# A four-layer streaming encoder on eight cores: block inputs kept twice, and transposed by DMAs instead of TensorE

## Chip, cores and metric

The kernel runs on the 8 NeuronCores of one Trainium2 chip, one program with no exchange between the cores. The metric is the device time of the slowest core in microseconds. Each core takes one half (4096 positions) of one of four sequences, with 144 positions of history ahead of it.

## The reference, cut to what matters

```python
for layer in range(4):
    if layer % 2 == 0:   # xa, ga, h, B, C, gb = split(x @ w_in), 6 x 1024 columns
        ya = per_group_linear(multi_scale_pool(xa)) * pool_scale * silu(ga)
        yb = B * causal_conv3(C * h) * silu(gb)
        y = concat([ya, yb]) @ w_out
    else:                # u, v, gc, a, b, gd = split(x @ w_in)
        v = layer_norm(v); sv = per_head(masked 128x128 mixing of v over positions)
        yc = u * sv * silu(gc)
        z = causal_conv31(a * sigmoid(b)); z = silu(layer_norm(z))
        yd = z * silu(gd)
        y = concat([yc, yd]) @ w_out
    x = layer_norm(alpha * x + y)
```

x is (4, 8192, 1024) in float32. All matmuls of the kernel run in bf16, and the residual stream stays in float32.

## The kernel before

**Stages.** Each layer l is cut into five stages s of 768, 896, 896, 768 and 768 positions (`STS`), and the stages run in the order of `seq`: all five of layer 0, then of layer 1, and so on, 20 in all. Layers 0 and 2 are even, 1 and 3 odd. Stage 0 of a layer also has a halo of earlier positions (`HX`: 144, 128, 64, 32). The layers hand on their outputs through DRAM, in float32: layer 0 and 2 write `xs_a`, layer 1 writes `xs_b`.

**The input of a stage.** The matmuls need the input channel-major: `xT[128 channels, 8, positions]` in bf16. The input is cut into subs of 128 positions (`in_subs`): 8 in the first stage of all, elsewhere 7 in stages 0 to 2 and 6 in stages 3 and 4, 133 in all. Stage 0 of layers 1, 2 and 3 begins with a sub of 128, 64 and 32 positions. For each sub, `T_load` (line 421) is a DMA on POOL's queue that reads float32 rows and casts them to bf16 into one of four slots of `xb16`. `T_sub` (line 427) transposes the slot by 8 matmuls against the identity (line 435) into one PSUM bank, and one copy brings them into xT: on ScalarE in odd layers (line 361, by `act`), on VectorE in even ones (line 442). The first four loads of the next stage are issued by `preload` in the middle of a stage, the others one by one as the slots come free (`t_one`, line 1165). In odd layers the positions are permuted within a sub, so that four interleaved phases lie apart (`rows`).

**Between two stages.** When the last unit of a stage is through, the program issues in this order: the weight load of `done_unit`, `R_load` of outputs 0 and 1 of the previous stage (float32 residual rows into `rbuf`, three slots, on SP's queue), the first four `T_sub`, and then:

- where the new stage is odd: one `out_early` if the previous stage was odd too (the first half of the output projection of output 0: 16 matmuls into two banks that stay held), then for each sub a `pre_odd_item` (line 839: 16 matmuls of 512 columns into two banks, a LayerNorm chain over VectorE and POOL, two evictions on ScalarE), with `T_sub` idx+2 and one step of the previous stage's `tail` (a chain on VectorE and ScalarE) between them, and then the outputs;
- where the new stage is even: the outputs at once, a `T_sub` behind each.

An output (`out_item`, line 602) is 32 matmuls of 512 columns (some of them done by `out_early`), residual, LayerNorm statistics on VectorE, a small power on POOL, a scaling on ScalarE, the addition of the bias on POOL (line 364, 128x1024) and a store from POOL's queue; in odd layers two background weight casts (`btick`) follow on the same queue. Outputs of odd layers are phase-major, so that some of them need two stores and two residual loads (`segs`).

**Order and waits.** Each engine has one in-order list. `finalize` (line 57) turns the reads and writes of each operation into semaphore waits, by keys: the input columns are `("xT", c)`, one key for each 128 columns (`xk`). Two operations that touch one key are ordered. DMAs on one channel name are ordered as well. Matmul results rotate over 8 PSUM banks (`nbank`), held ones left out:

```python
while S["ring"] % 8 in held:
    S["ring"] += 1
```

The weights of a unit (1 MB) rotate over three slots and come by SP's queue.

Of the kernel before, what the change touches and what calls it, by code (L numbers as in the profile page):

```python
# [8 lines left out]
BF16 = mybir.dt.bfloat16  # L9
# [3 lines left out]
D = 1024  # L13
# [179 lines left out]
def build_program():  # L193
    nc = bass.Bass("TRN2", target_bir_lowering=False)
    st = ExitStack()
    with st:
# [20 lines left out]
        wcol_d = dram("wcol", [2, 128, 32 * 36], F32, "ExternalInput")  # L217
        xs_a = dram("xs_a", [128 + NT, D], F32, "Internal")
        xs_b = dram("xs_b", [128 + NT, D], F32, "Internal")
        wu_s = dram("wu_s", [4, 12, 128, 4096], BF16, "Internal")  # L220
        wc_s = dram("wc_s", [2, 32, 128, 1152], BF16, "Internal")
        zd = dram("zd", [8, 128, 4, NB], BF16, "Internal")
# [191 lines left out]
        def hc(l, s):  # L414
            return HX[l] if s == 0 else 0
# [5 lines left out]
        def T_load(l, s, idx):  # L421
# [2 lines left out]
            sl = idx % 4  # L424
            dma(xb16[0:n, sl, :], rows(src, t0 + off, n, l % 2), xd(key, t0, n), [("xb16", sl)], "xin%d" % sl, eng="pool")

        def T_sub(l, s, idx):
            a, _ = STS[s]
            t0, n = in_subs(l, s)[idx]
            sl = idx % 4  # L430
            c0 = t0 - a + hc(l, s)
            b = nbank()
            pT = bank(b).bitcast(BF16)
            for j in range(8):
                P.op("pe", lambda e, j=j: e.transpose(out=pT[:, j * n:(j + 1) * n], in_=xb16[0:n, sl, j * 128:(j + 1) * 128], identity=ident[0:n, 0:n]),  # L435
                     reads=[("xb16", sl), "cid"], writes=[("ps", b)])
            i = pT[:, 0:8 * n].rearrange("p (j t) -> p j t", j=8)
            o = xT[:, :, c0:c0 + n]
            if l % 2 == 1:
                act(o, i, AF.Copy, [("ps", b)], xk(c0, c0 + n))  # L440
            else:
                P.op("dve", lambda e: e.tensor_copy(out=o, in_=i), reads=[("ps", b)], writes=xk(c0, c0 + n))
# [159 lines left out]
        def out_item(l, s, idx, rb):  # L602
            n, segs = out_subs(l, s)[idx]
            dst, dkey, doff = layer_out(l)
            c0 = sum(m[0] for m in out_subs(l, s)[:idx])
            slot = S["stat"] % 4
            S["stat"] += 1
            KQ = list(range(8, 16)) + [6, 7, 4, 5, 2, 3, 0, 1] if l % 2 == 0 else list(range(16))
            if idx in early_bs:
                bs = early_bs.pop(idx)  # L610
                ks = KQ[8:]
            else:
                bs = [nbank(), nbank()]
                ks = KQ
            out_mm(bs, n, c0, ks, KQ)
            held.difference_update(bs)
            for h in range(2):
                a_ = rbuf[0:n, rb, h * 512:(h + 1) * 512]
                stt(a_, a_, ALPHA, bank(bs[h])[0:n, 0:512], ALU.mult, ALU.add, [("r", rb, h), ("r", rb, 2), ("ps", bs[h])], [("r", rb, h)])
            ln_chain(slot, n, [rbuf[0:n, rb, 0:512], rbuf[0:n, rb, 512:1024]], [[("r", rb, 0)], [("r", rb, 1)]])  # L620
            rk = [("r", rb, 0), ("r", rb, 1), ("r", rb, 2)]
            r_ = rbuf[0:n, rb, :]
            stt(r_, r_, mvt[0:n, slot, 0:1], lng[0:n, :], ALU.add, ALU.mult, rk + [("mv", slot), "lng"], rk)
            act(r_, r_, AF.Copy, rk + [("rs", slot)], rk, scale=mvt[0:n, slot, 2:3])
            tt(r_, r_, lnb[0:n, :], ALU.add, rk + ["lnb"], rk, eng="pool")
            for i_, sg in enumerate(segs):
                dma(seg_rows(dst, doff, sg), rbuf[sg[0]:sg[0] + sg[1], rb, :], rk, seg_xd(dkey, sg), "st%d%d" % (rb, i_), eng="pool")

        def lcast_list(l):
            lst = []  # L630
# [490 lines left out]
        def preload():  # L1121
            k = state["k"] + 1
            if k < len(seq):
                l, s = seq[k]
                for idx in range(min(4, len(in_subs(l, s)))):
                    T_load(l, s, idx)

        for idx in range(4):
            T_load(0, 0, idx)
# [6 lines left out]
        for k in range(len(seq) + 1):  # L1136
            state["k"] = k
            prev = seq[k - 1] if k > 0 else None
            cur = seq[k] if k < len(seq) else None
            tail = state.get("tail", [])  # L1140
            state["tail"] = []
            outs = []
            if prev is not None:
                while wout0:
                    wout0.pop(0)()
                need([("woutl", prev[0], kq) for kq in range(16)])
                subs = out_subs(*prev)
                rbs = {}
                for idx in range(min(2, len(subs))):
                    rbs[idx] = R_load(prev[0], prev[1], idx)  # L1150

                def out_one(idx, prev=prev, subs=subs, rbs=rbs):
                    if idx + 2 < len(subs):
                        rbs[idx + 2] = R_load(prev[0], prev[1], idx + 2)
                    out_item(prev[0], prev[1], idx, rbs[idx])
                    if prev[0] % 2 == 1:
                        btick(2)

                outs = [(lambda idx=idx: out_one(idx)) for idx in range(len(subs))]
            if cur is not None:  # L1160
                l, s = cur
                subs_in = in_subs(l, s)
                ni = len(subs_in)

                def t_one(idx, l=l, s=s, ni=ni):
                    T_sub(l, s, idx)
                    if idx + 4 < ni:
                        T_load(l, s, idx + 4)

                if l % 2 == 1:  # L1170
                    (s0_, j0), (s1_, j1) = next_unit(), next_unit()
                    for idx in range(4):
                        t_one(idx)
                    if tail:
                        out_early(prev[0], prev[1], 0)
                        tail.pop(0)()
                    for idx in range(ni):
                        if 4 <= idx + 2 < ni:
                            t_one(idx + 2)
                        pre_odd_item(l, s, idx, (s0_, s1_))  # L1180
                        if tail:
                            tail.pop(0)()
                    done_unit(j0)
                    done_unit(j1)
                    while tail:
                        tail.pop(0)()
                    while outs:
                        outs.pop(0)()
                else:
                    nt = 0  # L1190
                    while nt < min(4, ni):
                        t_one(nt)
                        nt += 1
                    if k == 0:
                        stage_unit(1, [("xb16", 2)])
                        load_unit(1)
                        load_unit(2)
                    if tail:
                        for idx in range(2):
                            out_early(prev[0], prev[1], idx)  # L1200
                    while tail:
                        tail.pop(0)()
                    while outs or nt < ni:
                        if outs:
                            outs.pop(0)()
                        if nt < ni:
                            t_one(nt)
                            nt += 1
            else:
                for idx in range(3):  # L1210
                    out_early(prev[0], prev[1], idx)
                while tail:
                    tail.pop(0)()
                while outs:
                    outs.pop(0)()
            if cur is not None:
                l, s = cur
                if s == 0:
                    dma(lng[:], lng_d[l:l + 1, :].partition_broadcast(128), [], ["lng"], "k0")
                    dma(lnb[:], lnb_d[l:l + 1, :].partition_broadcast(128), [], ["lnb"], "k1")  # L1220
                    if l > 0:
                        urgent.extend(wout_list(l))
                if (l, s) == (0, 1):
                    bg.extend(fuse_loads(1) + lcast_list(1) + wc_items(0) + ga_list(2))
                if (l, s) == (1, 0):
                    bg.extend(lcast_list(2))
                if (l, s) == (2, 0):
                    bg.extend(lcast_list(3) + wc_items(1))
                left = 5 - s
                state["quota"] = -(-len(bg) // left)  # L1230
                state["pace"] = max(1, -(-state["quota"] // 12))
                if l % 2 == 0:
                    main_even(l, s)
                else:
                    state["tail"] = main_odd(l, s)
# [107 lines left out]
```

How the kernel before makes its waits and increments, by code:

```python
        def emit(engh, lst):  # L134
            for o in lst:
                for n, v in o.waits:
                    engh.wait_ge(sems[n], v)
                ins = o.fn(engh)
                if o.signal:
                    n, v = o.token
                    ins.then_inc(sems[n], 16 if o.chan is not None else 1)
# [17 lines left out]
        @block.sync  # L159
        def _(e):
            emit(e, per_eng["sp"])
            for n in sorted(sem_names):
                if n[0] == "c":
                    e.wait_ge(sems[n], counts[n])
```

## Time and profile before

| what | value |
|---|---|
| median of 2 runs | 4725.02 us (4410.29 and 5039.75) |
| the profiled execution | 4399.73 us |
| its span, slowest core | 4398.2 us (the eight cores 4386.2 to 4398.2) |
| mean granted clock of TensorE | 0.975 of full speed on that core |
| TensorE matmul busy | 94% |
| VectorE, ScalarE, GpSimd busy | 52%, 31%, 18% |
| DMA | 701.81 MB, mean 160 GB/s |

The profile is one execution, and the numbers of the argument are all of it. PE is TensorE's matmul row, PEld its weight loads, DVE VectorE, ACT ScalarE, POOL GpSimd, SPq the issuing of DMAs by SyncE. A matmul that follows another without a gap is counted busy for longer than the array needs for it, so differences between start times say more than the busy time.

### The profile page before, as it was taken

Reading aid. Unit: us, or ns where it says so; the run is one execution under the profiler, and the core shown is the slowest. Engines: PE = TensorE matmul, PEld = TensorE weight load, DVE = VectorE, ACT = ScalarE, POOL = GpSimd, SP = SyncE. Lnnn points to the kernel's source line nnn. Section 1 sums busy time; section 2 is a strip of 40 time slices with the busy share of each in tenths; the row PEclk is TensorE's granted clock in tenths of the full one; section 3 lists DMA queues with packets and bytes.
Section 4 is the critical chain, followed back from the end, with each engine's and each line's share of the span. In section 5 each row is a group of like instructions: output and inputs, shape, how many; then the busy total and the mean of one; then the engine's idle time right before and its main releaser. Section 6 shows DMA issues by size and latency. Waiting matters only on the chain.

```text
span 4398.2 us, 74712 instructions; the slowest of 8 cores (4386.2 to 4398.2 us)
## 1 busy us (share of the span) xinstructions
PE 4119.3 (94%) x24296; PEld 2318.4 (53%) x24416; DVE 2289.3 (52%) x3618; ACT 1359.0 (31%) x2430; POOL 792.7 (18%) x945
## 2 busy tenths in 40 slices
PE   6799999998988999999999999999998999999998
PEld 3345455554544546465645455555555464656564
DVE  3466564875252542626266564767733526262625
ACT  1223232233242423334322222222322333242423
POOL 3121212112013030302021212202020302011102
PEclk9899999999999999999999999999998999999999
DMA  9757665445859576474649445344447563737462
GB/s 244 186 155 142 157 150 146 153 154 127 223 130 208 155 156 195 138 203 139 201 133 183 122 131 142 126 144 147 136 153 194 156 188 110 209 117 207 135 203 86
DMA packets 388142, 701.81 MB, mean 160 GB/s; under 512 B 203138, under 2 KB 225026, under 8 KB 357044
## 3 DMA queue, kind: packets, MB, share of 16 engines
q1 hardware_dynamic: 288276, 538.73, 39.9%
q0 software_dynamic: 99488, 158.30, 18.6%
q8 instruction: 206, 3.38, 0.3%
q14 instruction: 172, 1.41, 0.1%
HBM read 652.78 MB, written 171.64 MB: 187 GB/s over the span
## 4 chain that ended last, share of the span: by engine, by line
PE 76%; DMA 13%; issue 3%; SPq 3%; DVE 3%; ACT 1%; POOL 1%; DVEq 0%; POOLq 0%; ACTq 0%
PE ps L355 75%; DMA xb<-xs_a 3%; DMA U<-wc_s 3%; SPq L380 3%; DVE U L364 1%; DMA wout_bf<-w_b 1%; DMA xb<-xin 1%; DMA xb<-xs_b 1%; PE ps L435 1%; DMA zd<-concat 1%; DMA rbuf<-xs_a 1%; ACT U L359 1%; DMA wu_s<-U 1%; DMA xs_b<-rbuf 1%; DMA rbuf<-w_out 1%
## 5 line engine op out<-in xcount | busy, mean ns | idle before, releaser
L355 PE MATMUL ps<-xT,wbuf 128*128 128x384 bf16 (+5 forms) x14208 | 2528.8, 340 | 49.3 <-ACT U L361 48.4
L355 PEld LDWEIGHTS ps<-xT,wbuf 128*128 128x128 bf16 x14208 | 1380.2, 98 | 1149.6 <-issue 69.2
L361 ACT ACTIVATE U<-ps 128x384 bf16<-128x384 f32 (+8 forms) x1200 | 603.1, 509 | 1324.4 <-PE ps L355 1187.9
L355 PE MATMUL ps<-wout_bf,concat 128*128 128x512 bf16 x4094 | 913.4, 381 | 20.5 <-DVE concat L364 11.9
L355 PEld LDWEIGHTS ps<-wout_bf,concat 128*128 128x128 bf16 (+1 forms) x4192 | 409.6, 98 | 507.7 <-issue 27.6
L364 DVE TENSOR_TENSOR U<-ps,U 128x448 bf16<-128x448 f32 (+3 forms) x480 | 283.4, 590 | 337.7 <-PE ps L355 291.8
L361 ACT ACTIVATE rbuf<-rbuf,mvt 128x1024 f32<-128x1024 f32 (+1 forms) x131 | 150.4, 1148 | 838.1 <-DVE rbuf L367 722.2
L355 PE MATMUL ps<-U 128*128 128x224 bf16 (+3 forms) x3040 | 314.8, 265 | 87.3 <-DMA U<-wc_s 68.8
L367 DVE SCALAR_TENSOR_TENSOR U<-ps,colp,Bias 128x224 f32<-128x224 f32 (+1 forms) x320 | 138.9, 434 | 460.9 <-PE ps L355 433.8
L364 POOL TENSOR_TENSOR rbuf<-rbuf,lnb 128x1024 f32<-128x1024 f32 (+1 forms) x131 | 308.0, 2351 | 264.0 <-ACT rbuf L361 244.8
L355 PEld LDWEIGHTS ps<-U 128*128 128x128 bf16 (+1 forms) x3040 | 289.8, 104 | 115.5 <-issue 105.0
L367 DVE SCALAR_TENSOR_TENSOR concat<-U,ps 128x384 bf16<-128x384 bf16 (+1 forms) x168 | 95.4, 569 | 487.9 <-PE ps L355 450.5
L367 DVE SCALAR_TENSOR_TENSOR rbuf<-rbuf,ps 128x512 f32<-128x512 f32 x262 | 177.1, 683 | 300.4 <-PE ps L355 228.1
L364 DVE TENSOR_TENSOR U<-U 128x896 f32<-128x896 f32 (+16 forms) x288 | 293.4, 1019 | 44.2 <-ACT U L361 21.0
L364 POOL TENSOR_TENSOR mvt<-mvt,smalls 128x1 f32<-128x1 f32 x196 | 128.3, 655 | 671.6 <-DVE mvt L371 668.4
L355 PE MATMUL ps<-wbuf,xT 128*128 128x512 bf16 x1018 | 237.6, 390 | 11.2 <-ACT xT L361 4.5
L359 ACT ACTIVATE U<-ps,colp 128x224 bf16<-128x224 f32 (+1 forms) x320 | 138.8, 434 | 314.2 <-PE ps L355 298.9
L367 DVE SCALAR_TENSOR_TENSOR U<-U,colp 128x896 f32<-128x896 bf16 (+2 forms) x160 | 175.1, 1094 | 106.8 <-ACT U L359 98.1
L380 POOL DMA_DIRECT2D xb<-xs_a x66 | 44.5, 681 | 991.4 <-PE ps L435 987.7
L364 DVE TENSOR_TENSOR concat<-U 128x448 bf16<-128x448 bf16 (+6 forms) x320 | 189.8, 594 | 42.3 <-DVE U L364 18.5
L359 ACT ACTIVATE U<-U,colp 128x768 bf16<-128x768 f32 (+4 forms) x160 | 171.6, 1073 | 50.2 <-DVE U L364 29.2
L367 DVE SCALAR_TENSOR_TENSOR rbuf<-rbuf,mvt,lng 128x1024 f32<-128x1024 f32 (+1 forms) x131 | 171.1, 1306 | 20.9 <-DVE mvt L371 13.9
(59 smaller groups left out, 1918.5 us busy)
## 6 DMA issues: line engine op xcount, KB each, us to landing
wbuf<-wu_s SPq DMA_DIRECT2D x232, 1024.0 KB, 6.2
U<-wc_s SPq DMA_DIRECT2D x320, 288.0 KB, 6.5
xs_a<-rbuf POOLq DMA_DIRECT2D x65, 512.0 KB, 3.0
wu_s<-w_o POOLq DMA_DIRECT2D x96, 256.0 KB, 9.5
rbuf<-xs_a SPq DMA_DIRECT2D x40, 512.0 KB, 6.8
wc_s<-U SPq DMA_DIRECT2D x64, 288.0 KB, 3.2
rbuf<-xin SPq DMA_DIRECT2D x33, 512.0 KB, 3.9
xb<-xs_a POOLq DMA_DIRECT2D x65, 256.0 KB, 15.0
```

What stands on the lines that cost most here:

```text
L355: P.op("pe", lambda e: e.matmul(o, lhsT=lhsT, rhs=rhs, start=start, stop=stop), reads=r, writes=w)
L359: P.op("act", lambda e: e.activation(out=o, in_=i, func=func, scale=scale, bias=bias), reads=r, writes=w)
L361: P.op("act", lambda e: e.activation(out=o, in_=i, func=func, scale=scale), reads=r, writes=w)
L364: P.op(eng, lambda e: e.tensor_tensor(out=o, in0=a, in1=b, op=op), reads=r, writes=w)
L367: P.op("dve", lambda e: e.scalar_tensor_tensor(out=o, in0=a, scalar=sc, in1=b, op0=op0, op1=op1), reads=r, writes=w)
L380: P.dma(lambda e: e.dma_start(out=o, in_=i), reads=r, writes=w, chan=chan, eng=eng)
L435: P.op("pe", lambda e, j=j: e.transpose(out=pT[:, j * n:(j + 1) * n], in_=xb16[0:n, sl, j * 128:(j + 1) * 128], identity=ident[0:n, 0:n]), ...
```

## The change

A second copy `xh` of every layer's input is kept in DRAM in bf16, already in the order of positions that the layer wants. For layers 1 to 3 it is written by a second store behind each output store (`H_store`, POOL's queue, casting). For layer 0 it is written from `xin`, DRAM to DRAM, by `H_cast` in `preload`. `T_sub` then is one transposing DMA on SP's queue from `xh` to `xT`. The first stage of all keeps the old way. Odd stages get a second `out_early`.

```diff
+        xh = dram("xh", [4, 256 + NT, D], BF16, "Internal")
...
+        def hk(l, t0, n):
+            return [("XH", l, c) for c in range((t0 + 256) // 16, (t0 + n + 256 + 15) // 16)]
+
+        def H_cast(s, idx):
+            t0, n = in_subs(0, s)[idx]
+            src, key, off = layer_in(0)
+            dma(xh[0, 256 + t0:256 + t0 + n, :], rows(src, t0 + off, n, 0), xd(key, t0, n), hk(0, t0, n), "xin%d" % (idx % 4), eng="pool")
+
+        def H_store(l, t0, n, seg, r_, rk, chan):
+            if l % 2 == 1:
+                o = xh[l, 256 + t0:256 + t0 + n, :].rearrange("(f b) d -> b f d", f=4)
+                k_ = hk(l, t0, n)
+            else:
+                o = seg_rows(xh[l], 256, seg)
+                k_ = [("XH", l, c, t0 % 4) for c in range((t0 + 256) // 16, (t0 + 4 * n + 256 + 12) // 16)]
+            dma(o, r_, rk, k_, chan, eng="pool")
+
         def T_sub(l, s, idx):
...
+            if (l, s) != (0, 0):
+                r = hk(l, t0, n)
+                if l == 2:
+                    r = [k_ + (f,) for k_ in r for f in range(4)]
+                o, i_ = xT[:, :, c0:c0 + n], xh[l, 256 + t0:256 + t0 + n, :]
+                done.update(xk(c0, c0 + n))
+                P.dma(lambda e: e.dma_start_transpose(out=o, in_=i_), reads=r, writes=xk(c0, c0 + n), chan="xt%d" % (idx % 4))
+                return
...
                 dma(seg_rows(dst, doff, sg), rbuf[sg[0]:sg[0] + sg[1], rb, :], rk, seg_xd(dkey, sg), "st%d%d" % (rb, i_), eng="pool")
+                if l < 3:
+                    H_store(l + 1, sg[2], sg[1], sg, rbuf[sg[0]:sg[0] + sg[1], rb, :], rk, "sh%d%d" % (rb, i_))
...
-                for idx in range(min(4, len(in_subs(l, s)))):
-                    T_load(l, s, idx)
+                if l == 0:
+                    for idx in range(len(in_subs(l, s))):
+                        H_cast(s, idx)
...
-                    if idx + 4 < ni:
+                    if (l, s) == (0, 0) and idx + 4 < ni:
                         T_load(l, s, idx + 4)
...
                         out_early(prev[0], prev[1], 0)
+                        out_early(prev[0], prev[1], 1)
                         tail.pop(0)()
```

## Rows read from the trace of the kernel before

**Rows 1.** The page's busy times of the engines.
```profile
PE 4119.3 (94%) x24296; PEld 2318.4 (53%) x24416; DVE 2289.3 (52%) x3618; ACT 1359.0 (31%) x2430; POOL 792.7 (18%) x945
```

**Rows 2.** Groups by line: busy us, mean ns | idle before, releasers.
```profile
L435 PE MATMUL ps<-cid_s,xb 128*128 128x128 bf16 (+1 forms) x1064 | 76.6, 227 | 93.4 <-DMA xb<-xs_a 52.8 <-DMA xb<-xin 35.5 <-DMA xb<-xs_b 5.1
...
L380 POOL DMA_DIRECT2D xs_b<-rbuf x46 | 26.7, 582 | 19.4 <-POOL rbuf L364 18.7 <-DVE mvt L371 0.6
```

**Rows 3.** Waits of PE, whole span: total us, times, longest.
```profile
PE ps L355 <- DMA U<-wc_s: 68.8, 32, 16.6
PE ps L435 <- DMA xb<-xs_a: 52.8, 10, 14.3
...
PE ps L355 <- ACT xT L361: 4.5, 6, 1.9
```

**Rows 4.** Waits of PE in the first 60 us (the first stage's own input).
```profile
PE ps L435 <- DMA xb<-xin: 31.7, 8, 11.2
```

**Rows 5.** Timeline of PE, from stage 2 to 3 of layer 1: start, us, what.
```profile
1524.07 1.95 PE L435 MATMUL ps<-cid_s,xb 128*128 128x128 bf16 x32
1526.08 3.40 PE L355 MATMUL ps<-wout_bf,concat 128*128 128x512 bf16 x15
1529.31 7.07 PE L355 MATMUL ps<-wbuf,xT 128*128 128x512 bf16 x32
1540.41 1.01 PE L435 MATMUL ps<-cid_s,xb 128*128 128x128 bf16 x8 [4.03 <-DMA xb<-xs_a]
1541.64 4.44 PE L355 MATMUL ps<-wbuf,xT 128*128 128x512 bf16 x15 [0.22 <-issue]
1545.91 0.61 PE L435 MATMUL ps<-cid_s,xb 128*128 128x128 bf16 x8
1546.36 3.62 PE L355 MATMUL ps<-wbuf,xT 128*128 128x512 bf16 x16
...
1561.68 38.58 PE L355 MATMUL ps<-wout_bf,concat 128*128 128x512 bf16 x174
```

**Rows 6.** The same stretch, POOL and ACT, first pre_odd_item.
```profile
1534.72 1.38 POOL L364 TENSOR_TENSOR mvt<-mvt,smalls 128x1 f32<-128x1 f32 x1 [7.52 <-DVE mvt L371]
...
1537.08 1.65 ACT L359 ACTIVATE U<-ps,mvt 128x512 bf16<-128x512 f32 x2 [4.70 <-POOL mvt L364]
```

**Rows 7.** The same stretch, SP's queue.
```profile
1493.32 31.69 SPq L380 DMA_DIRECT2D wbuf<-wu_s  x3
1525.23 2.25 SPq L380 DMA_DIRECT2D rbuf<-xs_a  x3
```

**Rows 8.** The page's DMA queues, and DMA issues: KB each, us to landing.
```profile
q1 hardware_dynamic: 288276, 538.73, 39.9%
...
wbuf<-wu_s SPq DMA_DIRECT2D x232, 1024.0 KB, 6.2
...
rbuf<-xs_a SPq DMA_DIRECT2D x40, 512.0 KB, 6.8
...
concat<-czd SPq DMA_DIRECT2D x40, 224.0 KB, 3.9
```

**Rows 9.** Timeline of PE, from stage 0 to 1 of layer 2.
```profile
2405.15 1.95 PE L435 MATMUL ps<-cid_s,xb 128*128 128x128 bf16 x32
...
2416.00 0.61 PE L435 MATMUL ps<-cid_s,xb 128*128 128x128 bf16 x8 [1.89 <-DMA xb<-xs_b]
...
2458.78 11.51 PE L355 MATMUL ps<-xT,wbuf 128*128 128x448 bf16 x60
```

**Rows 10.** Timeline of POOL in the outputs of a stage of layer 1.
```profile
1570.99 2.35 POOL L364 TENSOR_TENSOR rbuf<-rbuf,lnb 128x1024 f32<-128x1024 f32 x1 [2.10 <-ACT rbuf L361]
1573.91 0.62 POOL L380 DMA_DIRECT2D xs_b<-rbuf  x1 [0.57 <-POOL rbuf L364]
1574.53 1.09 POOL L380 DMA_DIRECT2D wu_s<-w_b  x2
1575.64 1.29 POOL L364 TENSOR_TENSOR mvt<-mvt,smalls 128x1 f32<-128x1 f32 x1
1578.37 2.36 POOL L364 TENSOR_TENSOR rbuf<-rbuf,lnb 128x1024 f32<-128x1024 f32 x1 [1.44 <-ACT rbuf L361]
```

**Rows 11.** The chain that ended last, 1500 to 1800 us: start, us, what.
```profile
1588.74 10.00 DMA xs_b<-rbuf
...
1599.23 11.94 DMA rbuf<-xs_a
```

## The prediction, as recorded before the changed kernel ran

> **What bounds the kernel now.** I read the page first: matmuls fill 94% of the span, no other engine more than 53% [rows 1]. So time is won only by taking work or waits from TensorE, and 279 us of the span are without a matmul. The groups by line then say what the transposes are: 1064 matmuls, 76.6 us busy, and 93.4 us of idle time ahead of them, all on loads of xb [rows 2]. Of these waits 31.7 us are in the first 60 us, in the stage that keeps the old way [rows 4]. The waits of PE name the others: conv weights 68.8 us, which the change leaves alone, and the eviction of the transposes, 4.5 us [rows 3]. The timeline between two stages of layer 1 shows how it goes: 32 transposes, 16 matmuls of the early output, two items of pre_odd_item, then a wait of 4.03 us for the fifth load, and after that a slower item (15 matmuls in 4.44 us, against 16 in 3.62 a little later) [rows 5]. The chain of waits shows that the outputs of layer 1 hang not on PE alone but on the cycle of rbuf: a store of 10.00 us, then a load of 11.94 [rows 11].
>
> The profiled execution took 4399.73 us, span 4398.2; of the two runs shown one is near it (4410.29), the other is 5039.75, and the median 4725 lies between them where no run was. I sum against the profiled execution, and forecast a run of its kind.
>
> **What is removed.** 125 of the 133 subs lose their TensorE transposes, 1000 matmuls. By starts, the first four subs of a boundary cost 2.0 us (1524.07 to 1526.08) and each later one 0.45 (1545.91 to 1546.36) [rows 5]: 3.35 us at a boundary with 7 subs, 2.9 with 6. There are 11 of the one and 8 of the other: 37 + 23 = 60 us. The waits for xb outside the first stage go: 93.4 - 31.7 = 62 us [rows 2, 4]. Where such a wait was 4 us or more, the item behind it ran 1 us slower [rows 5]; the same view shows six of them, 7 us. The wait for the eviction: 4.5 us [rows 3]. Together 133 us; this is the most that the change can win (3.0%). The T_loads leave POOL's queue and the H_stores come in, so POOL's load hardly changes in sum; only its place does. The evictions that leave ACT and DVE are off the chain (31% and 52% busy), and I count nothing for them.
>
> **The price of a transposing DMA.** The trace has none. A sub is 256 KB. The nearest rows by size and short pieces: concat<-czd, 224 KB in runs of 448 bytes or less, lands 3.9 us after its issue [rows 8]. From above, if each sub goes in pieces of 256 bytes (1024 of them) and each costs what the mean packet of SP's queue does: 39.9% of 16 engines' 4398 us over 288276 packets is 97 ns, so 1024 x 97 / 16 = 6.2 us of all engines. From below it moves like the weights (1024 KB in 6.2 us, so 256 KB in 1.6 us). I take about 2 us of service and 4 to 5 us to landing, by concat<-czd; what decides is 3.5 us, the time that an item of pre_odd_item takes on PE (7.07 us for two) [rows 5]. The Trainium skill ("DMA: Bandwidth & Descriptors", Latency and other measured facts) has one kernel's transposing DMAs at 261 GB/s, which would be an estimated 1.0 us for a sub; nothing in this trace shows it.
>
> **Odd stages behind odd ones (8).** A transposing DMA may write xT only when the last unit of the stage before has been read, and SP sends it behind the weight load and the residual loads. At 1524 us the residual loads leave at 1525.23 and take SP 2.25 us [rows 7], so the first transposing DMA leaves 3.5 us behind the last matmul. Ahead of it in the same queue are 1 MB of weights and about 1 MB of residual, some 8 us by 6.2 us for 1 MB [rows 8], so it lands at about 10 us. PE has two early outputs, 2 x 3.4 = 6.8 us [rows 5]. New wait: 3.2 us, 8 times: 26 us. The second early output adds no work, it only comes sooner. But it holds two more banks: 4 of 8 are left, two items. The first item's matmuls end at 1532.9 and its first bank is free when the first of two evictions is through, at 1537.9 [rows 6]. An item every second pair of banks then takes 3.5 + 5.0 = 8.5 us for two, instead of 7.07. Seven items end 29 us after the first began instead of 24.5, six 24.2 instead of 21: 4 x 4.8 + 4 x 3.2 = 32 us. Hidden it would be 0.
>
> **Stage 0 of layers 1, 3 and 2.** Layer 1 has no tail and no early output there: PE waits the whole 10 us. In layer 3 the halo is 32 positions, so that each sub touches two xT keys, and each transposing DMA waits until the one before has landed, at 5.5 us each (0.5 to 1 to issue, 4.5 to land); an item waits for the DMA behind its own. The seventh lands at about 8 + 6 x 5.5 = 41, and two items follow: 48 us, where 6 items need 21: 27 us. In layer 2 (halo 64) the same chain lies beside the outputs, but the residual loads stand behind it on SP: 3 us. Together 40 us.
>
> **Even stages.** PE has the outputs first, 2407 to 2458.8 us [rows 9]. The transposing DMAs of 7 subs, even at 6.2 us, need 43 + 8 us. They are covered by these matmuls, and I count nothing; were that cover gone, each stage would cost some 10 us.
>
> **POOL.** H_store is one issue for each store. In layer 1 there are 46 at 0.58 us [rows 2], and the outputs there run as a chain through POOL: bias 2.35, store 0.62, two casts 1.09, the power 1.29, ACT, bias again, 7.4 us from one to the next [rows 10], where PE needs 7.07. So 46 x 0.6 = 28 us land on the chain. An rbuf slot now also waits for the second store, on the cycle of rows 11. In layers 0 and 2 no casts stand there, and I count 5 us for all. Bounds: 0 (PE runs ahead by its banks) to 50 (every cycle of the slots 1 us longer too). I take 33.
>
> **Sum.** -133 + 26 + 32 + 40 + 33 = -2 us: 4398, and I say **4400 us**, no change.
>
> **Rivals.** (a) *The crossbar sets the pace of odd stages.* Decides from 3.5 us of service a sub. At 6.2 us, seven subs are through at 8 + 43.4 and the last item at 55, against 39 above: +16, four times; six subs +14.5, four times; layer 1 stage 0 +20; layer 3 +14; even stages 5 in all. That is +160: 4560 us. For it: short pieces, and loads of xb by POOL that already land late. Against it: concat<-czd in 3.9 us. The Trainium skill ("VectorE: DVE Perf Modes", The three transpose paths) gives 1309 ns for one 128x128 block by the crossbar and 390 ns on TensorE; if the 8 blocks of a sub went one after the other, an estimated 10.5 us, this rival would be worse still. 28%. (b) *The new waits hide.* The early outputs cover the first landing, banks free in time, POOL's extra issue falls into its gaps: only 10 + 27 + 3 + 5 remain of what is added, 4310 us. For it: VectorE and ScalarE are half idle. 12%. (c) *The DMA isn't a crossbar transpose but moves single elements*, 131072 of them a sub: thousands of us more. 2%; I leave it out of the range.
>
> **How the numbers follow.** My sum has 58%, its own range 4355 to 4450 (terms of 0 to 32 and 0 to 50 us). The range goes to the two rivals, 4310 to 4560; 8% lie below and 12% above. A measurement of this kernel tells about 2% from no change, 4312 to 4488. Faster than that is rival (b) alone: 0.12. Slower is (a) and (c): 0.28. The same: 0.60.
>
> **What would show it.** PE's transposes fall to 64, and waits named xb to 32 us, all in the first 60 us. At odd boundaries a wait for the DMA into xT of about 3 us, of 10 in layer 1 stage 0, and waits of PE for ACT line 359 in the items that follow. Even boundaries end 3 to 5 us sooner. POOL's step between outputs of layer 1 grows from 7.4 to about 8 us, and in layer 3 it doesn't. Transposing DMAs land 4 to 6 us after issue. The forecast is wrong if they come more than 3.5 us apart while several are queued (slower), if PE shows no wait at bank reuse (faster), or if even stages begin with a wait for xT.

## The result, and the profile after

The changed kernel takes 4427.45 us in the median of its runs, the kernel before 4400.82 us; the ratio is **1.0049, 95% interval 1.0035 to 1.0064**, some 22 us. The time lies inside my range of 4310 to 4560, but I had forecast no change, and it went up, by more than the interval. (Some runs of every kernel, here 4 to 15% longer, show a lower clock on one whole die or both, and all ratios leave them out.)

The page, and PE's waits on its core (the slowest, core 2), to be read against [rows 1] to [rows 4]:

```profile
span 4423.1 us, 72943 instructions; the slowest of 8 cores (4384.8 to 4423.1 us)
PE 4103.1 (93%) x23416; PEld 2267.5 (51%) x23416; DVE 2265.2 (51%) x3559; ACT 1300.4 (29%) x2364; POOL 815.3 (18%) x958
```

```profile
PE ps L356 <- DMA xT<-xh: 66.9, 10, 17.2
...
PE ps L356 <- DMA U<-wc_s: 44.9, 35, 3.5
PE ps L461 <- DMA xb<-xin: 31.6, 8, 13.4
PE ps L356 <- ACT U L360: 28.5, 22, 2.6
...
PE ps L356 <- DVE stt L562: 8.2, 4, 2.5
```

The waits for xb are down to the first stage's 31.6 us. In their place stand 66.9 us for the transposing DMAs, ten times, once at each odd boundary, and 28.5 us for the evictions at line 360 (line 359 before, 1.3 us there): that is bank reuse. Not one even boundary waits for xT.

What a transposing DMA is: the instruction row by tile (ns, min/median/max of the time that SP spends on the issue), and the issues (us to landing).

```profile
L456 SPq DMA_TRANSPOSE xT<-xh x125: 1218/1262/6352, 252.5 to 4150.4; - x125
```

```profile
xh<-xin POOLq DMA_DIRECT2D x26, 256.0 KB, 15.8
...
xT<-xh SPq DMA_TRANSPOSE x125, 4.5
```

In the median it lands in 4.5 us, as taken, but it occupies SP for 1.3 us and up to 6.4, where other issues there take a third to a half of a microsecond. And the median isn't what the odd boundaries wait for: the first transposing DMA of each, issued behind the weights and the residual loads, landed 7.2 to 14.7 us after its issue on core 0 (8.8 us at the boundary shown next).

The same boundary as in [rows 5], on core 0 (start, us, what; PEld is the weight load that goes ahead of each matmul). Counted from 0 as in the code it is the one from stage 1 to stage 2 of layer 1; the heading of those rows has its numbers one too high.

```profile
1510.87 6.85 PE L356 MATMUL ps<-wout_bf,concat 128*128 128x512 bf16 x31
1522.33 9.79 PE L356 MATMUL ps<-wbuf,xT 128*128 128x512 bf16 x31 [4.60 <-DMA xT<-xh]
...
1523.13 0.15 PEld L356 LDWEIGHTS ps<-wbuf,xT 128*128 128x128 bf16 x1 [0.27 <-issue]
1523.56 0.15 PEld L356 LDWEIGHTS ps<-wbuf,xT 128*128 128x128 bf16 x1 [0.28 <-issue]
...
1533.84 3.61 PE L356 MATMUL ps<-wbuf,xT 128*128 128x512 bf16 x16 [1.72 <-ACT U L360]
1538.02 3.61 PE L356 MATMUL ps<-wbuf,xT 128*128 128x512 bf16 x16 [0.56 <-DVE U L365]
1544.16 1.13 PE L356 MATMUL ps<-wbuf,xT 128*128 128x512 bf16 x4 [2.53 <-DVE stt L562]
1545.51 7.40 PE L356 MATMUL ps<-wbuf,xT 128*128 128x512 bf16 x27 [0.22 <-DVE mvt L372]
1553.44 3.61 PE L356 MATMUL ps<-wbuf,xT 128*128 128x512 bf16 x16 [0.52 <-ACT U L360]
1556.89 3.40 PE L356 MATMUL ps<-wout_bf,concat 128*128 128x512 bf16 x14
```

```profile
1511.47 1.65 SPq L381 DMA_DIRECT2D rbuf<-xs_a  x3
1513.22 15.11 SPq L456 DMA_TRANSPOSE xT<-xh  x7
```

Windows of the same core (stretch, length, busy times, granted clock, DMA share, GB/s):

```profile
1510.00:1518.00 8.00, 7.67 (x36) 3.33 (x34) 7.69 (x10) 4.86 (x6) 0.00 (x0) 1.00 0.70 240
1522.00:1530.00 8.00, 7.62 (x22) 2.97 (x24) 1.72 (x4) 0.00 (x0) 0.00 (x0) 0.63 0.92 160
1530.00:1544.00 14.00, 9.35 (x42) 3.77 (x40) 12.44 (x23) 6.03 (x8) 5.33 (x6) 1.00 0.03 8
1544.00:1557.00 13.00, 12.10 (x48) 5.16 (x50) 6.72 (x17) 6.93 (x9) 2.52 (x6) 0.87 0.05 6
```

Three things follow each other. PE waits 4.60 us for the first sub. It comes out of the wait at the lower of its two clock levels (0.63 granted on average over the 8 us; weight loads, and so matmuls, 0.43 us apart at first; 31 matmuls in 9.79 us, where [rows 5] have 32 in 7.07). And then only four banks are free, so items go in pairs, with 1.7 and 2.5 us between, and behind the second pause the clock is lower once more (0.87). From the last unit's end to the outputs it is 46.1 us, against 37.4 before plus 3.4 of early output, which has moved in from the outputs.

To see the whole, I took the starts and ends of PE's groups from the timelines of **all eight cores** and cut the span at two points a stage: the end of the last unit, where a "boundary" starts (the items and the outputs lie in it), and the first matmul of the next stage's own units, where it ends. Means over the cores, us:

| | before | after | difference |
|---|---|---|---|
| 4 boundaries into layer 0 | 208.6 | 197.4 | -11.2 |
| 5 boundaries into layer 2 | 258.1 | 237.7 | -20.4 |
| 5 boundaries into layer 1 | 392.0 | 412.1 | +20.1 |
| 5 boundaries into layer 3 | 384.2 | 397.8 | +13.6 |
| units of layer 0 | 759.4 | 772.1 | +12.7 |
| units of layer 1 | 817.4 | 820.0 | +2.6 |
| units of layer 2 | 692.7 | 694.1 | +1.4 |
| units of layer 3 | 776.6 | 766.6 | -10.0 |
| first input and last outputs | 103.2 | 107.5 | +4.3 |
| span | 4392.2 | 4405.2 | +13.0 |

So the even layers win 31.6 us at their boundaries, the odd ones lose 33.7, and layer 0 loses 12.7 inside its stages. On the slowest core the span is 24.9 us longer.

The ten odd boundaries, split further (same means): PE's waits in them grow from 57.0 to 104.2 us, the 33.5 us of transposes are gone, and the remaining matmuls, the same ones in both kernels, take 706.5 us instead of 687.3. More waiting is thus 47 us of it, and slower matmuls 19. The experiments take the sums apart; they use the same cuts and the same means.

### The profile page after: what moved, and what is told of

Read it like the earlier page. It is cut to its first block, busy times and chain, and to the rows that moved or that the text cites. A ratio compares the mean times of both kernels' runs of the same rounds, so it can differ in the third digit from the quotient of the medians.

```text
span 4423.1 us, 72943 instructions; the slowest of 8 cores (4384.8 to 4423.1 us)
## 1 busy us (share of the span) xinstructions
PE 4103.1 (93%) x23416; PEld 2267.5 (51%) x23416; DVE 2265.2 (51%) x3559; ACT 1300.4 (29%) x2364; POOL 815.3 (18%) x958
## 3 DMA queue, kind: packets, MB, share of 16 engines
q1 hardware_dynamic: 418996, 571.18, 44.4%
q0 software_dynamic: 71824, 158.34, 18.6%
## 4 chain that ended last, share of the span: by engine, by line
PE 75%; DMA 11%; DVE 4%; issue 4%; SPq 3%; POOL 2%; ACT 1%; DVEq 0%; POOLq 0%; ACTq 0%
PE ps L356 75%; SPq L381 3%; DMA U<-wc_s 3%; DMA xT<-xh 2%; DMA wout_bf<-w_b 2%; DVE U L365 1%; POOL mvt L365 1%; DMA zd<-concat 1%; POOL rbuf L365 1%; DMA wu_s<-U 1%; DMA rbuf<-w_out 1%; DVE stt L562 1%; DMA wbuf<-wu_s 1%; ACT U L360 1%; ACT rbuf L362 0%
## 5 line engine op out<-in xcount | busy, mean ns | idle before, releaser
L356 PE MATMUL ps<-wout_bf,concat 128*128 128x512 bf16 (+1 forms) x4192 | 916.8, 381 | 18.7 <-DVE concat L365 11.3
L365 POOL TENSOR_TENSOR mvt<-mvt,smalls 128x1 f32<-128x1 f32 x196 | 155.5, 793 | 2246.4 <-DVE mvt L372 2244.3
L356 PE MATMUL ps<-wbuf,xT 128*128 128x512 bf16 x1040 | 258.7, 411 | 103.9 <-DMA xT<-xh 66.9
L356 PEld LDWEIGHTS ps<-wbuf,xT 128*128 128x128 bf16 x1040 | 105.8, 104 | 256.7 <-issue 159.2
L365 DVE TENSOR_TENSOR concat<-U 128x448 bf16<-128x448 bf16 (+6 forms) x320 | 190.4, 596 | 38.6 <-DVE U L365 17.8
L368 DVE SCALAR_TENSOR_TENSOR rbuf<-rbuf,mvt,lng 128x1024 f32<-128x1024 f32 (+1 forms) x131 | 180.6, 1378 | 26.8 <-DVE mvt L372 21.8
## 6 DMA issues: line engine op xcount, KB each, us to landing
wu_s<-w_o POOLq DMA_DIRECT2D x96, 256.0 KB, 11.9
```

What stands on the lines that cost most here:

```text
L356: P.op("pe", lambda e: e.matmul(o, lhsT=lhsT, rhs=rhs, start=start, stop=stop), reads=r, writes=w)
L365: P.op(eng, lambda e: e.tensor_tensor(out=o, in0=a, in1=b, op=op), reads=r, writes=w)
L368: P.op("dve", lambda e: e.scalar_tensor_tensor(out=o, in0=a, scalar=sc, in1=b, op0=op0, op1=op1), reads=r, writes=w)
```

## The experiments

Each kernel's ratio is to the kernel before.

**The second early output taken out of the changed kernel** (e1).

```diff
                         out_early(prev[0], prev[1], 0)
-                        out_early(prev[0], prev[1], 1)
                         tail.pop(0)()
```

> The changed kernel with the second early output taken out again (the kernel before has one). The changed kernel is at 1.005 of before. Theory A (the two banks it holds are a cost): the waits of PE for the evictions (ACT line 360, 28 us in the changed trace) nearly go, but PE reaches its first wait for xT 3.4 us earlier at 8 boundaries (+27), so the time stays near the changed kernel's, ratio to before 1.002 to 1.006. Rival B (the second early output is cover and costs no banks worth naming): the waits for xT grow by 27 us and nothing comes back, 1.010 to 1.012.

Measured 1.0038 (1.0019 to 1.0056). On core 0:

```profile
PE ps L356 <- DMA xT<-xh: 98.2, 10, 17.4
...
PE ps L356 <- ACT U L360: 9.5, 9, 1.8
```

Waits for xT 28 us up on the same core's 70.1, eviction waits nearly gone. Theory A: at the boundaries cover and banks weigh the same here, as those of the odd layers are as long as with two (411.1 and 398.8). The units of layer 1 are 14 us shorter in this profile, which I can't explain; the two ratios can't be told apart.

**The second early output put into the kernel before** (e7, the same line added).

> The kernel before with nothing changed but a second early output at the odd boundaries with a tail. Theory A (two more banks held cost the items 3 to 5 us at 8 boundaries, and the cover saves little since the first four subs are transposed at once): slower, 1.003 to 1.007, with waits of PE for the evictions at line 359 that the kernel before has only 1 us of. Rival B (3.4 us more of cover per boundary meets the late loads of xb and wins): 0.994 to 0.999.

Measured **1.0095** (1.0066 to 1.0124): theory A, and dearer than I said. Odd boundaries +18.6 and +11.9 us, units of layer 1 +6. Core 0 of it:

```profile
PE ps L355 <- ACT U L359: 38.7, 30, 3.4
...
PE ps L435 <- DMA xb<-xs_a: 18.8, 2, 12.1
...
PE ps L435 <- ACT U L359: 8.8, 6, 1.9
```

The second early output is cover here too: the waits for xb fall from 52.8 us [rows 3] to 18.8. But those for the evictions rise from 1.3 to 47.5, and the net cost is 30 us at the eight boundaries that have it.

**The bf16 store behind layer 1, made twice** (e2).

```diff
             dma(o, r_, rk, k_, chan, eng="pool")
+            if l == 2:
+                dma(seg_rows(xh2[l], 256, seg), r_, rk, [("XH2", n_) for n_ in k_], "z" + chan, eng="pool")
```

> The changed kernel, with the bf16 store behind each output of layer 1 made twice (the second into a DRAM tensor that nobody reads): 46 more DMA issues on POOL's queue and nothing else. Theory A (POOL's queue is on the chain of layer 1's outputs, 0.6 us an issue): +28 us or more, ratio to before 1.011 to 1.014. Rival B (POOL has gaps there, and PE runs ahead by its banks): under 8 us, 1.005 to 1.007.

Its runs are too few for a ratio (lowest 4458.49 us). Its profiled execution, mean over cores 4442.2 us, is 37 above the changed kernel's, 29.8 of them in the units of layer 1. Theory A by size. The edit is more than the issues, though: the second store also keeps its `rbuf` slot for longer and moves bytes, and PE waits 31 us for the residual step of the outputs (DVE rbuf) in the units of layer 1, against 14 in the changed kernel (means of the eight cores). How much of the price is POOL's issue time and how much the slot was not separated.

**Layer 2 the old way** (e10): no store behind layer 1.

```diff
-            if (l, s) != (0, 0):
+            if l in (0, 1, 3) and (l, s) != (0, 0):
...
-                if l < 3:
+                if l + 1 in (0, 1, 3):
                     H_store(l + 1, sg[2], sg[1], sg, rbuf[sg[0]:sg[0] + sg[1], rb, :], rk, "sh%d%d" % (rb, i_))
```

> The changed kernel with layer 2 the old way: no bf16 store behind layer 1, loads of xb and TensorE transposes in layer 2. It gives up 5 even boundaries (about 22 us) and wins back the store on POOL's queue. By the doubled store (about 40 us longer stages of layer 1), theory A (the store costs 25 to 40 us): ratio 0.999 to 1.004 and the stages of layer 1 as long as before, some 10 us in sum over 812. Rival (only a second store hurts, the first falls into gaps): 1.009 or more.

Measured 1.0059 (1.0045 to 1.0073), between the two: the units of layer 1 fall from 820.0 to 799.5, so the store costs 20 us there, and the boundaries into layer 2 give back 22. POOL on core 0 of the changed kernel, as [rows 10]:

```profile
1573.47 2.35 POOL L365 TENSOR_TENSOR rbuf<-rbuf,lnb 128x1024 f32<-128x1024 f32 x1 [1.44 <-ACT rbuf L362]
1576.75 0.57 POOL L381 DMA_DIRECT2D xs_b<-rbuf  x1 [0.93 <-POOL rbuf L365]
1577.32 0.52 POOL L381 DMA_DIRECT2D xh<-rbuf  x1
1577.82 0.50 POOL L381 DMA_DIRECT2D xs_b<-rbuf  x1
1578.31 0.50 POOL L381 DMA_DIRECT2D xh<-rbuf  x1
1578.81 1.04 POOL L381 DMA_DIRECT2D wu_s<-w_b  x2
1579.86 0.59 POOL L365 TENSOR_TENSOR mvt<-mvt,smalls 128x1 f32<-128x1 f32 x1
1581.84 2.34 POOL L365 TENSOR_TENSOR rbuf<-rbuf,lnb 128x1024 f32<-128x1024 f32 x1 [1.39 <-ACT rbuf L362]
```

8.4 us from one bias addition to the next with two segments, where the kernel before needs 7.4. Note that 799.5 is 18 us below the kernel before: without the old way in layer 1 its units are shorter, and the store gives that back. The changed kernel's +2.6 hides both.

**The residual loads behind the transposing DMAs** (e3). The first two `R_load` calls of a boundary are issued after the first four `T_sub`:

```diff
                     for idx in range(4):
                         t_one(idx)
+                    r_first()
```

> The changed kernel with the first two residual loads of each boundary issued behind the first four transposing DMAs instead of ahead of them on SP's queue. Theory A (the first transposing DMA is late because SP issues and the engines move 1 MB of residual ahead of it): it lands 2 to 4 us earlier at 10 odd boundaries, ratio to before 0.997 to 1.000. Rival B (its own service and latency set the wait, or the residual then comes late for the outputs): no change, 1.004 to 1.007.

Measured 1.0018 (1.0004 to 1.0032). On core 0:

```profile
PE ps L356 <- DMA xT<-xh: 28.3, 5, 14.2
```

The waits fall by 42 us and the odd boundaries by 50 (384.1 and 375.4), so the place in the queue was the cause of the late first sub. In the means of the eight cores all waits of the odd boundaries fall from 104.2 to 70.2 us, and the same matmuls from 706.5 to 690.1: with the waits the slow matmuls go as well. But the edit holds at the even boundaries too, and the units of layers 0, 2 and 3 grow by 14, 10 and 4 us, probably because the residual then comes late for the outputs; 18 us of the span are left.

**Only the even layers** (e4) **and only layer 0** (e5): the condition of e10 with (0, 2) and (0,), one early output.

> Transposing DMAs only where the new stage is of an even layer (0 and 2); layers 1 and 3 load and transpose on TensorE as before, with one early output; bf16 stores only behind layer 1. In the changed trace the even boundaries are 3 to 5 us shorter each (9 of them, 38 us in all). Theory A (the odd boundaries take back what the even ones win, and the store behind layer 1 costs some 20 us): 4375 to 4390 in the profile, ratio 0.994 to 0.998. Rival B (the store costs nothing): 0.990 to 0.992. Rival C (the even gain is itself given back later, since the stages after it start on evictions that lag): 0.999 or more.

> Transposing DMAs in layer 0 alone (stages 1 to 4, from the copy that DMAs make of xin), all other layers as before, no bf16 store behind an output at all, one early output. The changed trace has these four even boundaries 2 to 5 us shorter, 14 us in all. Theory A (an even boundary keeps what it wins): ratio to before 0.996 to 0.998. Rival (the gain is given back in the stage that follows, or the DRAM to DRAM copies cost it): 0.999 to 1.002.

Measured 1.0031 (0.9985 to 1.0076) and 1.0042 (1.0025 to 1.0058). For e4 that is rival C's number, with an interval that takes in 1; e5 is slower than even its rival had it. The even boundaries keep their gain (-8, and -20 into layer 2 in e4). But the units of layer 0 grow by 14.5 and 15.5 us, in e5 with not one transposing DMA outside layer 0 and no bf16 store, and in e4 the store adds 22 to layer 1. What both have in layer 0 are the 26 copies of xin, DRAM to DRAM by POOL's queue. By stage (e5) the growth is 4 us in stage 0, where no transposing DMA has been sent yet, and 12 us in stage 2; stages 1, 3 and 4 are as long as before.

**Prefetch** (e8). The first four subs of a stage go, in the middle of the stage before, into the slots of xb16, which are free, and VectorE copies them into xT at the boundary:

```diff
+        def T_pre(l, s, idx):
+            t0, n = in_subs(l, s)[idx]
+            sl = idx % 4
...
+            o, i_ = xb16[:, sl, 0:8 * n].rearrange("p (j t) -> p j t", j=8), xh[l, 256 + t0:256 + t0 + n, :]
+            P.dma(lambda e: e.dma_start_transpose(out=o, in_=i_), reads=r, writes=[("xb16", sl)], chan="xt%d" % (idx % 4))
...
+                if idx < 4:
+                    v = xb16[:, sl, 0:8 * n].rearrange("p (j t) -> p j t", j=8)
+                    P.op("dve", lambda e: e.tensor_copy(out=o, in_=v), reads=[("xb16", sl)], writes=xk(c0, c0 + n))
+                    return
```

> The changed kernel with the first four transposing DMAs of each stage sent in the middle of the stage before into the four slots of xb16 (free there), and copied by VectorE into xT at the boundary; the copies of xin are made a little earlier; one early output. Only the last two or three subs are transposed straight into xT. Theory A (the odd boundaries lose because a DMA into xT can't start before the last unit is read, and what it costs is that wait, the slow clock behind it and the banks): waits for xT fall from 67 us to under 20, the stretch from boundary to outputs in odd stages falls from 38 to 46 us to 30 to 36, ratio 0.990 to 0.995. Rival (the chain of the tail on VectorE and ScalarE and the POOL chain of the outputs of layer 1 bound these stretches anyway): 0.998 to 1.003.

Measured 1.0084 (1.0057 to 1.0111), and both theories miss. The odd boundaries do what A says and more (369.7 and 359.1: 42 and 39 below the changed kernel, 22 and 25 below the kernel before). But the units of layer 0 grow to 811.7 and of layer 2 to 724.4. Stage 0 of layer 2 shows why: SP's queue, a part of POOL's, PE, the row of the prefetching DMAs over the whole span, and a window of all engines (columns as above; core 0).

```profile
2301.50 42.27 SPq L381 DMA_DIRECT2D wbuf<-wu_s  x5
2343.82 44.03 SPq L481 DMA_TRANSPOSE xb<-xh  x4
2388.02 6.36 SPq L381 DMA_DIRECT2D wbuf<-wu_s  x3
```

```profile
2345.33 1.11 POOL L381 DMA_DIRECT2D wout_bf<-w_out  x2 [8.90 <-DVE U L799]
2346.43 1.04 POOL L381 DMA_DIRECT2D wu_s<-w_o  x2
```

```profile
2408.75 11.48 PE L356 MATMUL ps<-xT,wbuf 128*128 128x416 bf16 x51 [32.51 <-DMA wbuf<-wu_s]
```

```profile
L481 SPq DMA_TRANSPOSE xb<-xh x76: 1222/2143/15804, 131.1 to 4087.8; - x76
...
DMA to landing us min/median/max: 2.7/6.6/34.4
```

```profile
2343.00:2388.00 45.00, 33.24 (x193) 18.65 (x191) 21.31 (x33) 10.16 (x19) 8.57 (x16) 0.91 1.18 123
```

Four transposing DMAs hold SP for 44 us, one of them alone for 15.8, and the weights stand behind them: PE waits 32.51 us for these. The 16 DMA engines are full in these 45 us (a DMA share of 1.18), with the background casts of weights among their work.

**The casts moved off the outputs of layer 1** (e13, on e8).

```diff
                     out_item(prev[0], prev[1], idx, rbs[idx])
-                    if prev[0] % 2 == 1:
-                        btick(2)
...
             utick(4)
+            btick(3)
```

> The kernel with prefetched transposing DMAs, and the two background weight casts behind each output of an odd stage issued in the middle of the stage instead. Theory A (POOL's queue bounds the outputs of layer 1: store, bf16 store, two casts, the power): the layer 1 stages get 5 to 10 us shorter than in the kernel with prefetch alone, 25 to 40 us in all, ratio 0.984 to 0.990. Rival (the casts collide elsewhere, or the cycle of the rbuf slots is the bound): the same as with prefetch alone.

Measured 1.0063 (1.0044 to 1.0081); the units of layer 1 are 821.9 us against 823.9 in e8. The rival: taking the casts from behind the outputs wins nothing. They went to the middle of the same stages, so that they may cost there what they cost behind the outputs; what they cost in all was not tried.

**Prefetch for odd stages only** (e15), where the DMAs come from the quieter part of the span; even stages as in the change.

```diff
-                if idx < 4:
+                if l % 2 == 1 and idx < 4:
                     v = xb16[:, sl, 0:8 * n].rearrange("p (j t) -> p j t", j=8)
...
+                if l % 2 == 1:
+                    for idx in range(min(4, len(in_subs(l, s)))):
+                        T_pre(l, s, idx)
```

> The changed kernel with prefetch (four transposing DMAs into xb16 in the middle of the stage before, VectorE copies at the boundary) for odd stages alone; even stages transpose straight into xT behind the outputs as in the changed kernel; one early output. With prefetch everywhere the odd boundaries were 4 to 16 us shorter than before, but stages of layer 0 and stage 0 of layer 2 grew by 25 to 35 us each, where SP's queue stood 23 to 44 us on four transposing DMAs. Theory A (those stages lose because the issue of a transposing DMA holds SP while the DMA engines are full of background casts): they come back to their old length, ratio to before 0.982 to 0.990. Rival (the stages of layer 0 and 2 grow for another reason, or the gain of the odd boundaries is given back in their stages): 0.998 or more.

Measured **0.9898** (0.9868 to 0.9928), median 4359.47 us. The units of layers 0 and 2 are back at 772.9 and 693.7, the odd boundaries stay at 370.9 and 359.6. Theory A by place and sign; the size is at the end of what I gave. Layer 2 is the clean case. In e8 the copies of xin were also made earlier, and here they are back in their old place, so the return of layer 0 has two possible causes. On core 0 what was the wait for the DMA is now one for the copies:

```profile
PE ps L356 <- DVE xT L457: 23.5, 10, 3.1
...
PE ps L356 <- ACT U L360: 8.7, 9, 1.6
```

**Variants of it**: even layers the old way (e16), layer 2 the old way (e17), layer 0 the old way (e18), and e16 without any early output (e19). The layers are chosen by the set in the condition, here e18's, and e19 drops one line:

```diff
-            if (l, s) != (0, 0):
+            if l in (1, 2, 3) and (l, s) != (0, 0):
...
-                        out_early(prev[0], prev[1], 0)
                         tail.pop(0)()
```

> The same prefetch for layers 1 and 3, and layers 0 and 2 all the old way (loads of xb, TensorE transposes, no bf16 store behind layer 1, no copies of xin). It gives up the 9 even boundaries (some 30 us) and the store on layer 1's chain (10 to 40 us). Theory A: within 0.005 of the kernel with even stages transposed too, 0.984 to 0.993. Rival (the store costs nothing here): 0.007 or more slower than that kernel.

> Prefetch for layers 1 and 3, transposing DMAs straight into xT in layer 0, layer 2 the old way, so no bf16 store behind layer 1. Against the kernel that does layer 2 by DMA as well it gives up 5 even boundaries (22 us) and saves the store. Theory A (the store on POOL's chain costs 10 to 25 us there): within 0.003 of that kernel. Rival (it costs 40): 0.004 faster or more.

> Prefetched transposing DMAs for layers 1 and 3, direct ones for layer 2, and layer 0 the old way, without the DRAM to DRAM copies of xin. The kernel with layer 0 by DMA too is at 0.990 of before. Layer 0 alone by DMA was 1.004 although its boundaries were shorter. Theory A (the copies of xin collide with the background casts in stages 0 to 2 of layer 0 and cost 10 to 25 us, more than the 14 us that the boundaries win): 0.984 to 0.988. Rival (they are free): 0.992 to 0.994.

> The prefetch kernel with layers 0 and 2 the old way (0.990 of before), with no early output at all at the odd boundaries, so all 8 banks are free for the items. Theory A (with the input there at once, no cover is needed and two more banks are worth 1 to 3 us at 8 boundaries): 0.984 to 0.989. Rival B (two held banks cost nothing, and the early output hides the copies and the tail): 0.991 to 0.996.

| kernel | ratio, interval | boundaries into 0 / 2 | units of 0 / 1 | odd boundaries |
|---|---|---|---|---|
| e15 all by DMA | 0.9898, 0.9868 to 0.9928 | 199.0 / 238.4 | 772.9 / 820.3 | 370.9, 359.6 |
| e16 even old | 0.9898, 0.9860 to 0.9935 | 210.4 / 257.5 | 760.3 / 801.8 | 372.4, 361.9 |
| e17 layer 2 old | 0.9899, 0.9877 to 0.9922 | 199.3 / 259.4 | 773.7 / 806.8 | 369.9, 358.4 |
| e18 layer 0 old | 0.9871, 0.9849 to 0.9892 | 209.8 / 238.3 | 760.0 / 823.2 | 371.3, 358.6 |
| e19 no early | 0.9906, 0.9888 to 0.9924 | 209.3 / 256.8 | 760.4 / 799.9 | 378.9, 369.7 |

The columns show two trades that come out even. Layer 0 by DMA wins 11 us at its boundaries, and its units cost 13 more wherever the copies of xin are made (e15, e17) and next to nothing where they aren't (e16, e18): this is theory A of e18 in its place, but the time of e18 can't be told from e15's, as the intervals overlap. The copies and the direct transposing DMAs of layer 0 come and go together in all these kernels; that it is the copies is argued from stage 0 of e5, not shown alone. Layer 2 by DMA wins 19 to 21, and the store costs 14 to 21 in layer 1. e19 lies between its theories: without the early output PE waits longer for the copies (52.3 us on core 0, 24.5 in e16), and the odd boundaries are 14 us longer in the profile, but the ratios of e16 and e19 can't be told apart. The odd layers' prefetch alone (e16) is worth the whole per cent.

## Why the prediction was wrong

My sum was -2 us, of terms of about 130 us each way, and the truth +13 in the mean of the profiled cores, +25 on the slowest, and 22 us by the ratio. The sign of such a sum hangs on errors of a tenth of its terms. Against my steps:

- **Removed, even boundaries.** PE time 5 x 3.35 + 4 x 2.9 = 28 and some 9 us of waits, less 3 for layer 2 stage 0: -34. Measured -31.6. That they are covered by the outputs, and that nothing waits there for xT: right.
- **Odd boundaries: the step that failed.** I had 96 us going (the rest of the 133) and 95 coming (26, 32 and 37), 0; measured +33.7. By kind, my terms say 37 us more of waiting, 32 less of transposes and 7 less of slow matmuls; measured are 47 more, 33.5 less and 19 more. So most of the miss, 26 us, is one term: I took a clean 3.5 us for each item's matmuls behind the new waits, though I had counted 7 us for the slow items behind the old ones. At the boundary shown the granted clock is 0.63 behind the wait for the input and 0.87 behind the pause for banks, 2.7 us for the first two items alone, and where e3 takes 34 us of waits away, the same matmuls take 16 us less.
- **The first sub.** The other 10 us are waits. The first sub came 11.5 us after the last unit at the boundary shown, at layer 1 stage 0 17 us, where I had 10. My 8 us for the 2 MB ahead of it was low by my own rate, 6.2 us for 1 MB. For seven subs I had 39.3 us to the outputs; core 0 shows 43.5, 46.1, 46.0 and 44.4. For six, 34.2, and 38.6 to 40.3. At layer 3 stage 0 I was too dear: 48 against 40, as the chained DMAs, behind the first, were issued 3.1 to 4.8 us apart and not 5.5. The mechanisms were there: the DMA behind the residual loads (e3 removes it and most of the wait) and the banks (e7 and e1). The evictions and their chain cost 37 us of waits in the changed kernel, 8 before; my 32 was near.
- **POOL.** 28 us in layer 1 and 5 elsewhere; taking the store away gives 14 (e15 to e17) to 21 (e18 to e16, 20 from the changed kernel to e10), doubling it 30. The store does cost, the term is a quarter to a half too large, and whether it is the issue or the slot stays open. Missed beside it: without that store the units of layer 1 are 11 to 18 us shorter than in the kernel before (e17, e16, e10), now that their input no longer comes the old way. In e10 9 of them are in stage 0, where the waits for conv weights fall from 9.4 to 3.4 us. In layer 3 of the changed kernel, too, the 10 us are in stage 0, and the same waits fall from 20.1 to 9.9. Why they do was not tried.
- **The copies of xin.** I gave H_cast no term at all. Layer 0 by way of them costs 13 us in its units (e15 and e17 against e16 and e18; 15.5 in e5). What exactly they collide with was not isolated.
- **The transposing DMA.** 2 us of service and 4 to 5 to landing: 4.5 measured in the median, and rival (a), a pace above 3.5 us a sub, did not come: the seven at the boundary shown are issued in 15.1 us. That its issue holds SP for 1.3 us and more I had bounded at 0.5 to 1.
- **Rival (b)** did not come either: the waits for xT and those at bank reuse both show.
- The last outputs take 65.3 us before and 67 to 69 us in every kernel with layer 3 by DMA; why stays open.

That the time lies so near the forecast is luck in part. The 34 us of the odd boundaries and the 13 of layer 0 are partly cancelled by the units of layer 1, which are 2.6 us longer where I had 28, and by those of layer 3, 10 us shorter.

## What to carry to other kernels

A transfer that replaces an engine's work at a stage boundary has to be compared by when it may start, not by how long it takes: here its destination is free only after the last reader, and by then other transfers stand ahead of it. 4.5 us of landing in the median became an input that came 10 to 18 us after the last unit, with PE at a lower clock afterwards. Price a new wait with the slower matmuls behind it. The remedy was a second destination that was already lying free, with a cheap copy at the boundary, and to use it only where the DMA engines are not full. Work moved forward as cover is not free: count the banks it holds, and try it alone.

## What the hardware showed that I had not expected

- Issuing a transposing DMA of 256 KB takes SP's queue 1.2 us at least, and it lands 4.5 us after in the median (3.0 to 15.4). With the DMA engines full one issue took 15.8 us and its landing 33.2 us (e8), and everything behind it on the queue waited.
- Two more PSUM banks held over a stretch of LayerNorm items cost the kernel before 0.95% net of what the early work covered (e7), more than all TensorE transposes of one layer.
- TensorE came out of a wait of 4.6 us at 0.63 of full clock over 8 us; matmuls of 512 columns that follow each other took 0.43 us each at first instead of 0.22. Over ten boundaries such stretches made the same matmuls 19 us longer.
